# A two-layer mixer and expert trunk on eight cores: when routing runs inside a block, and what the GpSimd queue carries around it

**Profile.** One profiled execution on the slowest core, in us unless ns is written; L12 is line 12 of the kernel. 1 busy time (PEld: TensorE's weight loads), 2 busy tenths in 40 slices (PEclk: granted clock), 3 DMA queues, 4 the chain that ended last, 5 costly groups with the idle time before them and its releaser, 6 DMA issues.

```text
span 1899.8 us, 29666 instructions; the slowest of 8 cores (1859.6 to 1899.8 us)
## 1 busy us (share of the span) xinstructions
PE 1320.5 (70%) x9578; PEld 942.2 (50%) x9578; DVE 850.0 (45%) x2083; ACT 573.6 (30%) x887; POOL 653.5 (34%) x787
## 2 busy tenths in 40 slices
PE   3398998989516776884727999797961574687930
PEld 2276766766314443552415777575641343354620
DVE  3446555555641231341534766664465122222337
ACT  1054443434201221221122555352420121222325
POOL 3632324232414342352223333433242332343423
PEclk8699998988757887997867999898875687898975
DMA  6599775747698998989744656463659799998665
GB/s 139 112 131 127 144 130 68 110 68 127 117 129 210 217 204 217 210 175 191 137 146 78 116 124 142 66 123 68 118 98 159 162 224 209 217 220 199 124 193 214
DMA packets 65156, 283.08 MB, mean 149 GB/s; under 512 B 17501, under 2 KB 19029, under 8 KB 49612
## 3 DMA queue, kind: packets, MB, share of 16 engines
q0 software_dynamic: 34560, 164.11, 55.3%
q1 hardware_dynamic: 30156, 116.42, 19.1%
q10 hardware_dynamic: 256, 0.20, 0.0%
HBM read 333.82 MB, written 135.17 MB: 247 GB/s over the span
## 4 chain that ended last, share of the span: by engine, by line
PE 40%; DMA 24%; DVE 14%; issue 10%; POOL 5%; ACT 3%; another core or an unknown queue 2%; DVEq 1%; POOLq 0%; SPq 0%; ACTq 0%
DMA arena<-x1b,tcol 18%; PE ps L530 7%; PE ps L740 5%; DVE arena L1028 4%; PE ps L698 3%; PE ps L480 3%; PE ps L695 3%; PE ps L576 3%; PE ps L482 3%; PE ps L602 2%; DMA gd<-gab,idxs 2%; DVE rsc L1031 2%; PE ps L495 2%; POOL lnr L1552 2%
## 5 line engine op out<-in xcount | busy, mean ns | idle before, releaser
L1761 POOL DMA_INDIRECT x1d<-arena,tcol x96 | 154.3, 1607 | 387.9 <-ACT arena L972 307.4
L530 PE MATMUL ps<-arena 128*128 128x256 bf16 (+1 forms) x2108 | 235.7, 273 | 0.3 <-issue 0.3
L530 PEld LDWEIGHTS ps<-arena 128*128 128x128 bf16 x2108 | 202.1, 99 | 27.9 <-issue 0.5
L695 PE MATMUL ps<-arena 128*128 128x384 bf16 (+1 forms) x1024 | 169.8, 310 | 32.7 <-DVE arena L1031 18.3
L1031 DVE TENSOR_TENSOR arena<-arena,ps 128x384 bf16<-128x384 f32 x128 | 70.6, 554 | 223.1 <-PE ps L698 211.0
L698 PE MATMUL ps<-arena 128*128 128x384 bf16 (+1 forms) x1024 | 168.7, 309 | 1.5 <-issue 1.5
L683 PE MATMUL ps<-identb,arena 128*128 128x128 bf16 x768 | 63.3, 248 | 147.5 <-DMA arena<-x1b,tcol 147.5
L1552 POOL TENSOR_TENSOR lnr<-lnmv,mhalf 128x1 f32<-128x1 f32 x66 | 82.9, 1256 | 240.1 <-DVE lnmv L1024 209.2
L695 PEld LDWEIGHTS ps<-arena 128*128 128x128 bf16 x1024 | 101.0, 100 | 81.3 <-issue 37.7
L576 PE MATMUL ps<-arena 128*128 128x512 bf16 x528 | 128.7, 388 | 17.3 <-DVE arena L1028 15.6
L961 ACT ACTIVATE arena<-ps 128x384 f32<-128x384 f32 x128 | 62.9, 491 | 244.6 <-PE ps L695 232.8
(11 more groups left out here) (181 smaller groups left out, 2257.9 us busy)
## 6 DMA issues: line engine op xcount, KB each, us to landing
arena<-wst SPq DMA_DIRECT2D x48, 1024.0 KB, 19.2
x1d<-arena SPq DMA_DIRECT2D x33, 512.0 KB, 17.5
arena<-x1d SPq DMA_DIRECT2D x33, 512.0 KB, 8.1
wst<-w_gate POOLq DMA_DIRECT2D x16, 1024.0 KB, 13.6
wst<-w_up POOLq DMA_DIRECT2D x16, 1024.0 KB, 19.9
wst<-w_down POOLq DMA_DIRECT2D x16, 1024.0 KB, 28.4
arena<-w_gate POOLq DMA_DIRECT2D x16, 1024.0 KB, 20.1
arena<-w_up POOLq DMA_DIRECT2D x16, 1024.0 KB, 35.7
```

The costliest lines, as they stand in the source:

```text
L530: ins = pe.matmul(ps[:, bank, q * 256:q * 256 + n], M.Dk[cc][:, k, :], M.hb[b % 2][:, cc, k:k + n], start=k == 0, stop=k == CW - 1)
L695: ins = pe.matmul(ps[:, pg, 0:n], Wg[:, k, fc * 128:(fc + 1) * 128], xg[:, k, 0:n], start=k == 0, stop=k == 7)
L1761: pool.indirect_dma_start(out=x1d, out_offset=bass.IndirectOffsetOnAxis(ap=tcol[:, q:q + 1], axis=0), in_=yo_b[n % NYO], in_offset=None, b ...
```

**Old kernel.**

| what | before |
|---|---|
| time, median of 3 runs (lowest to highest) | 1900.84 us (1898.68 to 1901.86) |
| profiled execution, its own time / span of its slowest core | 1901.55 us / 1899.8 us |
| spans of the 8 cores | 1859.6 to 1899.8 us, granted clock 0.825 to 0.835 |
| busy: PE, DVE, ACT, POOL | 70%, 45%, 30%, 34% of the span |
| DMA of software queue 0 / hardware queue 1 | 164.11 MB, 55.3% / 116.42 MB, 19.1% of 16 engines' span |
| moved | 283.08 MB, mean 149 GB/s |
| stretch 130 to 430 us (mixer of layer 0) | PE busy 271.69 us, clock 0.93, DMA share 0.72 |
| stretch 500 to 940 us (experts of layer 0) | PE busy 277.24 us, clock 0.80, DMA share 0.94 |
| stretch 1000 to 1330 us (mixer of layer 1) | PE busy 289.42 us, clock 0.92, DMA share 0.55 |
| stretch 1400 to 1860 us (experts of layer 1) | PE busy 277.56 us, clock 0.79, DMA share 0.87 |

**Computes.**

```python
def hybrid_mixer(x, ...):
    z = jnp.einsum('bsd,df->bsf', x, w_in) + b_in                # 1024 -> 2048
    u, v, a, g = jnp.split(z, 4 parts of 512, axis=-1)
    y_a = gmlp_spatial_gating(gelu(u), gelu(v), ...)              # tril(W_s) inside chunks of 128
    y_b = conformer_conv(a, g, ...)                               # GLU, causal conv of 31, group norm, silu
    return jnp.einsum('bsf,fd->bsd', concat([y_a, y_b]), w_out) + b_out

def grouped_moe(x, w_router, router_bias, w_gate, w_up, w_down):
    scores = softmax(t @ w_router)                                # 16 experts, 4 groups of 4
    sel = (scores + router_bias).reshape(T, 4, 4)
    group = argmax(top_k(sel, 2)[0].sum(-1))                      # one group of the four
    expert = top-2 inside that group; gate = renormalised scores of the two
    h = silu(t @ w_gate[e]) * (t @ w_up[e]) * combine             # expert width 512
    return sum over the chosen experts of h @ w_down[e]

def reference(x, ...):
    for l in range(2):
        x = layer_norm(ALPHA * x + hybrid_mixer(x, ...), ln1_g[l], ln1_b[l])
        x = layer_norm(ALPHA * x + grouped_moe(x, ...), ln2_g[l], ln2_b[l])
    return x
```

**Patch.** Routing groups become (0), (1, 2, 3), (4, 5, 6), (7), (8), in place of (0), (1, 2), (3, 4), (5, 6), (7), (8). The chain's parts move inside the iteration: `route_a` behind the first `h_out`, `route_b` ahead of the residual, the count matmuls behind the output projection, `route_c` behind `v_norm`. Slots are written block by block, by the table `SLOTTED`, instead of group by group. The 24 conversions are spread as 3, 3, 4, 4, 4, 3, 3 over iterations 0 to 6, where they were 3 in each of iterations 0 to 7, and the first nine expert loads are issued earlier. At the start, block 1 is cast, transposed and copied ahead of block 0's projection work, conv matrix 2 is built by ScalarE, four mixer weights are issued early, and the token ids are written by doubling. In layer 0's expert stage two of the next layer's mixer weights are issued at expert 13 and the other four behind the last addition.

```diff
@@ -36,7 +36,11 @@
 BLOCKS = [(0, 1)] + [(1 + 2 * b, 2) for b in range(8)]
 NBLK = len(BLOCKS)
 LAST = NBLK - 1
-GROUPS = ((0,), (1, 2), (3, 4), (5, 6), (7,), (8,))
+GROUPS = ((0,), (1, 2, 3), (4, 5, 6), (7,), (8,))
+
+SLOTTED = {3: (0,), 6: (1, 2), 7: (3,), 9: (4, 5, 6), 10: (7,)}
+
+CONVERTED = (3, 3, 4, 4, 4, 3, 3)
 NX = 10
 
 
@@ -62,7 +66,7 @@
 for _family, _names in (("setup", "c_eps c_gseg c_ident c_utri g_ident g_pm01 ids pidx pm_ch pm_par pm_pidx pt_par pt_wsp pcol pcopy "
                                   "wmt ch brow rowf dk halo0 wsp xi0"),
                         ("route", "rx rexp eb cnt gab flag p_route tcol tcol_ p_gate"),
-                        ("final", "flv fmean fin fsum fsq flr"), ("xl", "fl"), ("gv", "vv"), ("sq", "gln gr gth sq"), ("p_u", "p_u p_v"), ("st", "st"), ("lv", "lv2"), ("lr", "lr2")):
+                        ("final", "flv fmean fin fsum fsq flr"), ("xl", "fl"), ("small_", "out"), ("fill", "gseg"), ("l1", "l2"), ("gv", "vv"), ("sq", "gln gr gth sq"), ("p_u", "p_u p_v"), ("st", "st"), ("lv", "lv2"), ("lr", "lr2")):
     for _name in _names.split():
         SHARED[_name] = _family
 
@@ -622,6 +626,9 @@
             def mixer(l):
                 groups = [g for g, bs in enumerate(GROUPS) if full(l, bs[0])]
                 for i in range(-2, LAST + 3):
+                    if l == 0 and i == -1:
+                        for j, t in tiles_of(1):
+                            tr(0, 1, j, t)
                     if blk(i + 1):
                         p_proj(l, i + 1, 0)
                     if full(l, i - 2):
@@ -642,10 +649,13 @@
                             v_proj(l, i, j)
                     if full(l, i - 1) and BLOCKS[i - 1][1] > 1:
                         out(l, i - 1, 1)
+                    for g in groups:
+                        if GROUPS[g][-1] + 2 == i:
+                            route(l, g)
                     if full(l, i):
                         u_proj(l, i, 0)
                         u_proj(l, i, 1)
-                    if blk(i + 2):
+                    if blk(i + 2) and (l, i) != (0, -1):
                         for j, t in tiles_of(i + 2):
                             tr(l, i + 2, j, t)
                     if full(l, i):
@@ -659,9 +669,6 @@
                     if full(l, i - 1) and BLOCKS[i - 1][1] > 1:
                         logits(l, i - 1, 0)
                         x32(l, i - 1, 1)
-                    for g in groups:
-                        if GROUPS[g][-1] + 2 == i:
-                            route(l, g)
                     if l == 0 and i == -2:
                         params_a(0)
 
@@ -889,6 +896,12 @@
                     act.wait_ge(*at("x2", l, i))
                 act.activation(out=M.xc[i % 2], in_=M.xt[i % NX], func=AF.Copy).then_inc(*on("xc", l, i))
 
+            def conv_matrix_2():
+                act.wait_ge(*at("pcopy", 0))
+                for k in range(CW):
+                    ins = act.activation(out=mixbuf[0].Dk[2][:, k, :], in_=cmat[:, :], func=AF.Copy, scale=cwc[:, 4 * k + 2:4 * k + 3])
+                ins.then_inc(*on("dk", 0, 2))
+
             def route_exp(l, g):
                 Q = Route(l, g)
                 act.wait_ge(*at("rx", l, g))
@@ -897,6 +910,9 @@
             def mixer(l):
                 groups = [g for g, bs in enumerate(GROUPS) if full(l, bs[0])]
                 for i in range(-2, LAST + 3):
+                    if l == 0 and i == -1:
+                        for j, _ in tiles_of(1):
+                            cast_x(0, 1, j)
                     if blk(i + 1):
                         tanh_h(l, i + 1, 0)
                         tanh_h(l, i + 1, 1)
@@ -913,7 +929,9 @@
                         rstd(l, i, 0)
                         for j, _ in tiles_of(i):
                             gelu_v(l, i, j)
-                    if blk(i + 2):
+                    if l == 0 and i == -1:
+                        conv_matrix_2()
+                    elif blk(i + 2):
                         for j, _ in tiles_of(i + 2):
                             cast_x(l, i + 2, j)
                     if full(l, i - 1):
@@ -1370,13 +1388,20 @@
                 groups = [g for g, bs in enumerate(GROUPS) if full(l, bs[0])]
                 for i in range(-2, LAST + 3):
                     if l == 0 and i == -2:
+                        evict_xT(0, 0, 0, 0)
                         params_a(0)
+                        conv_matrices(0, 0)
+                        for j, t in tiles_of(1):
+                            evict_xT(0, 1, j, t)
                     if full(l, i - 1):
                         gn_mul(l, i - 1, 1)
                     if blk(i + 1):
                         h_out(l, i + 1, 0)
                     if full(l, i - 2):
                         logits_out(l, i - 2, BLOCKS[i - 2][1] - 1)
+                    for g in groups:
+                        if GROUPS[g][-1] + 2 == i:
+                            route_a(l, g)
                     if blk(i + 1):
                         h_out(l, i + 1, 1)
                         h_out(l, i + 1, 2)
@@ -1385,17 +1410,17 @@
                     if blk(i + 1):
                         h_out(l, i + 1, 3)
                     if l == 0 and i == -1:
+                        conv_matrices(0, 1)
                         params_b(0)
                         pidx_copy()
-                        for cc in range(3):
-                            conv_matrices(0, cc)
                         rows_of_bias(0)
+                    if l == 1 and blk(i + 2):
+                        norm2(BLOCKS[i + 2][0])
                     for g in groups:
                         if GROUPS[g][-1] + 2 == i:
-                            route_a(l, g)
-                    if l == 1 and blk(i + 2):
-                        for j, t in tiles_of(i + 2):
-                            norm2(t)
+                            route_b(l, g)
+                    if l == 1 and blk(i + 2) and BLOCKS[i + 2][1] > 1:
+                        norm2(BLOCKS[i + 2][0] + 1)
                     if full(l, i - 1):
                         residual(l, i - 1, 0)
                         norm1(l, i - 1, 0)
@@ -1408,23 +1433,20 @@
                     if full(l, i):
                         for j, _ in tiles_of(i):
                             v_norm(l, i, j)
+                    for g in groups:
+                        if GROUPS[g][-1] + 2 == i:
+                            route_c(l, g)
                     if full(l, i - 1) and BLOCKS[i - 1][1] > 1:
                         norm1(l, i - 1, 1)
-                    if blk(i + 2) and l == 0:
+                    if 0 <= i and blk(i + 2) and l == 0:
                         for j, t in tiles_of(i + 2):
                             evict_xT(l, i + 2, j, t)
-                    for g in groups:
-                        if GROUPS[g][-1] + 2 == i:
-                            route_b(l, g)
                     if full(l, i):
                         gn_end(l, i, 0)
                         mix_add(l, i, 0)
                         mix_add(l, i, 1)
                     if full(l, i - 1) and BLOCKS[i - 1][1] > 1:
                         logits_out(l, i - 1, 0)
-                    for g in groups:
-                        if GROUPS[g][-1] + 2 == i:
-                            route_c(l, g)
                 counts(l)
 
             def experts(l):
@@ -1611,13 +1633,20 @@
                 ins.then_inc(*on("dk", 0, 3))
 
             def token_ids():
+
+                ids = [gab_a[l][:, :, :, 1] for l in range(DEPTH)]
                 pool.wait_ge(*at("pidx"))
-                for l in range(DEPTH):
-                    for b in range(NBLK):
-                        for j, i in tiles_of(b):
-                            ins = pool.tensor_scalar(out=gab_a[l][:, 2 * b + j, :, 1], in0=pidx[:, 0:1].to_broadcast([128, 2]),
-                                                     scalar1=i * 128.0, scalar2=None, op0=ALU.add)
-                ins.then_inc(*on("ids"))
+                pool.tensor_scalar(out=ids[0][:, 0, :], in0=pidx[:, 0:1].to_broadcast([128, 2]), scalar1=0.0, scalar2=None, op0=ALU.add)
+                for t in (2, 3):
+                    ins = pool.tensor_scalar(out=ids[0][:, t, :], in0=pidx[:, 0:1].to_broadcast([128, 2]),
+                                             scalar1=(t - 1) * 128.0, scalar2=None, op0=ALU.add)
+                ins.then_inc(*step("pool_own"))
+                for n in (2, 4, 8):
+                    pool.wait_ge(*now("pool_own"))
+                    pool.tensor_scalar(out=ids[0][:, 2 + n:2 + 2 * n, :], in0=ids[0][:, 2:2 + n, :], scalar1=n * 128.0, scalar2=None,
+                                       op0=ALU.add).then_inc(*step("pool_own"))
+                pool.wait_ge(*now("pool_own"))
+                pool.tensor_copy(out=ids[1][:, 2:, :], in_=ids[0][:, 2:, :]).then_inc(*on("ids"))
 
             def sigmoid_end(l, b, cc):
                 c0, n = cols(l, b)
@@ -1669,45 +1698,49 @@
```

(73 more changed lines are left out.)

**Forecast.** TensorE was taken to pace the mixers, setup work the start, the GpSimd DMA queue the expert stage. Terms 21 + 30 + 12 + 28 = 91 us, taken as 80, gave 1821 us, between 1790 and 1855.

**After the run.** New time over old: 0.9686, so faster.

The changed kernel takes 1838.85 us (median of 4 runs, 1834.39 to 1851.37) where the kernel before takes 1900.99 us: a ratio of 0.9686, 95% interval 0.9637 to 0.9734, or 62.1 us less. The profiled execution took 1834.39 us; its cores span 1791.7 to 1832.8 us, at granted clocks of 0.837 to 0.848.

The account below looks back on a forecast made before the run.

Parts of the forecast that it names:

- The four terms of the forecast: Opening 21 us, routing 30, block 7's routing leaving the tail 12, slot writes landing earlier 28; sum 91 us.
- The 11 us that were taken off for a head start waited for again: Expert stage, fed by transfers: part of a head start may be waited for again, so 80 us taken of 91.
- Opening: Kernel start: value projection at about 70 us instead of 91.27, 21 us less, all on the path.
- The price of a chain before: Mixer routing: TensorE idles 6.80 us, next convolution fills 13.21 us, about twice usual; up to 13 us, three times per layer.
- Routing in mid-block with longer chains: Mixers: two longer chains per layer remain, part behind the counts still delays additions; 15 us gained per layer, 30 in all.
- most of the chain's first part would fit VectorE's free time: Mixer routing: most of the first part fits the free time; in layer 1 the second normalization shares the gap.
- Block 7's routing leaving the tail: Mixer tails: block 7's routing leaves the tail, gaining 6 us per layer, 12 in all.
- Slot writes landing earlier: Tails: last slot writes land in about 8 us instead of 19.36 and 25.77; 11 and 17 gained, 28 in all.
- The way to the other side: Mixers: six-tile chains delay residuals, TensorE clock drops, conversions slow slot writes; opening's gain eaten, 1908 us; chance slower 0.03.

**Why the prediction was right in sum, and wrong in some of its steps.**

The forecast was 1821 us between 1790 and 1855; measured were 1838.85. The main cause of the gain is the shorter opening: with the new opening alone added to the kernel before, the time came to 0.9796 of it (0.9708 to 0.9884), and the start, up to the ScalarE square behind the first full block's convolution, was 29.5 us shorter on the mean of the cores, all of it kept to the end (32.9 us over the whole execution). Behind it come the routing, 18.4 us when it alone was added, and the earlier expert loads and conversions on GpSimd's queue, 9.6 us alone. The later mixer weights give 7.2 us net in one pair of executions, and their sign is open (below). The four make 68.1 us against 61.8 for the whole. One stretch alone, the additions of layer 0, took 337.6, 342.2 and 346.4 us in three kernels that don't differ in it, so the rest is within what single executions differ by.

That the time fell inside the range is in part luck. The four terms of the forecast (21, 30, 12 and 28 us) measured 29.6, 16.8, -9.0 and 17.3, together 54.7 of 91; another 7.1 us came from stretches that had no term. The 11 us that were taken off for a head start waited for again, and the width of the range, covered what the terms missed.

- **Opening (block 1 copied first, a conv matrix on ScalarE, weights early, token ids by doubling), forecast 21 us: right in its mechanism, too small.** It gave 29.6; block 1's projection started at 50.86 us instead of 69.75 and the value projection at 65.36 instead of 91.27. With the old id writes put back alone into the changed kernel 6.8 us came back, since there the 34 writes take 14.07 us (0.41 each) and not the 25.73 of before. In the kernel before, the first eight took 1.67 us each, just while VectorE built its conv matrices; the chain of work that ended last has the writes, the timeline of VectorE the matrices:

```profile
45.45 13.36 POOL gab L1618 x8
```

```profile
45.20 12.89 DVE L1031 TENSOR_TENSOR arena<-cmat,cwc 128x2048 bf16<-128x2048 f32 x6
```

The Trainium skill, "SBUF — State Buffer", section "SBUF: two separate sides", says that VectorE and GpSimd share one port pair, which is locked for a whole instruction when a VectorE operation reads two inputs from SBUF while a GpSimd operation reads SBUF too. The trace agrees: the matrices are such operations, about 2.15 us each (12.89 / 6), and eight writes took as long as six of them. Which of the copy, the matrices and the weights gives the other 22.8 us isn't shown.
- **The price of a chain before, up to 13 us three times per layer: too high, from a row read wrongly.** It was the wait of 6.80 us and a next convolution that "fills 13.21 us". That row of the chain of work names another core or an unknown queue. TensorE's own record of this convolution, in the timeline of the kernel before, is of usual length:

```profile
300.06 6.97 PE L530 MATMUL ps<-arena 128*128 128x256 bf16 x62
```

ScalarE went on only at 313.66 us on this core (7), and why isn't known: on all 8 cores the convolutions behind layer 0's chains of blocks 1 and 2 and of blocks 3 and 4 have records of 6.96 to 6.97 us, and on cores 0 to 4 ScalarE goes on within 0.5 us of their end. On the mean of the cores the steps from one square to the next that hold a chain took 29.0, 31.3 and 31.1 us in layer 0, against about 21 without: 8 to 10 us each.
- **Routing in mid-block with longer chains, forecast 15 us in each layer: right for layer 0 (13.7), wrong for layer 1 (3.1).** The failed step is that most of the chain's first part would fit VectorE's free time in layer 1 as well. There it runs from 1149.73 to 1159.5 us between two normalizations, the residual comes about 10 us late, TensorE waits 7.55 and 4.79 us, and the next convolution takes 9.34 us instead of 6.96. The step from one square to the next that holds the chain is 39.8 us on the mean of the cores instead of 23.9. In layer 0 it is 30.6 instead of 23.3: 4.69 us of waiting and a convolution of 9.39 us. What helps layer 1 is that only one chain is left with a projection behind it, where two were: with routing groups of two blocks in the same mid-block places its mixer took 335.3 us, against 322.1 with groups of three and 325.2 before (one execution each). In layer 0 the two weren't separated.
- **Block 7's routing leaving the tail, forecast 6 us gained per layer: wrong, and of the wrong sign.** The tails, from the square of block 8 to the last slot write, grew by 5.2 and 3.8 us, and by 5.2 and 3.7 with the routing alone added to the kernel before. In the last iterations no convolution of a next block gives VectorE free time. The chain stands in front of block 8's residual (456.15 us) and its end in front of the second norm, and TensorE waits 10.52 us for the transposed tile instead of 7.21. In the timelines of TensorE, of before:

```profile
522.28 3.56 PE L602 MATMUL ps<-wr,arena 128*128 128x16 f32 x16 [7.21 <-ACT arena L878]
```

and after:

```profile
457.63 1.89 PE L580 MATMUL ps<-arena 128*128 128x512 bf16 x8 [3.37 <-DVE arena L1046]
...
474.17 3.56 PE L606 MATMUL ps<-wr,arena 128*128 128x16 f32 x16 [10.52 <-ACT arena L885]
```

- **Slot writes landing earlier, forecast 28 us in both layers: right mechanism, too large.** The rows were those of the slowest core, 19.36 and 25.77 us. The mean over the cores is 14.9 and 16.0 before, 6.2 and 7.4 after: 17.3 us. With the earlier expert loads and conversions alone the landings were nearly as short (6.9 and 7.4), and of 16.6 us gained there 9.6 were left, since the additions behind them took 1.9 and 3.3 us longer. This is the discount that was feared for everything; the opening alone and the routing alone showed none.
- **Mixer weights behind the additions, counted as nothing: two effects were left out, and their net is open.** They leave room for layer 0's experts: 337.6 us of additions against 352.3 with the weights put back among them, though kernels that don't differ in this stretch spread by 9 us. At the start of layer 1 the loads of x beside them land after a median of 31.0 us instead of 7.4, and that stretch takes 85.5 us against 78.0. With the weights put back the kernel took 1834.80 and 1843.71 us, no more than the changed kernel, so the times show no gain.

The way to the other side, a loss by routing and clock that eats the opening's gain, didn't happen in the whole, but its mechanism is there: in layer 1 the six-tile chain holds the residual back and the convolution behind it takes 9.34 us. With routing groups of two blocks in mid-block, where this happens twice, layer 1's mixer was 13.2 us longer than in the changed kernel.

**What to carry to other kernels.**

In an engine-by-engine pipeline, a serial chain on a second engine should go where that engine waits for the matmuls, and fewer, longer chains are better than many short ones when each of them stops the matmul engine once (here a step of 39.8 us once with chains of six tiles, of 38.5 us twice with four). The free time must be looked up for every layer and for the last iterations apart: work that fits one block's gap may have no gap in a layer with one more normalization, or at the end, where no next convolution hides it. Small writes and loads at the start of a kernel are to be suspected on the path until shown otherwise; what was saved at the start here was kept to the end. A landing time read on the slowest core is no price for all of them, and a row of the chain that names an unknown queue is not to be read as work of an engine.

**What the runs showed of the hardware that was not expected.**

- In layer 0's mixer the granted clock of some cores is 0.77 to 0.81 for over 100 us, while TensorE is busy nearly without a gap (59.49 of 60 us), and 62 matmuls take 8.34 us instead of 6.96. In the window from 170 to 230 us this was so on all 8 cores with routing groups of two blocks in mid-block, on cores 0 to 3 with the 34 id writes put back, on cores 2 and 3 with the mixer weights back among the experts, and on no core of the kernel before, the changed kernel, or those with the opening, the routing or the earlier loads and conversions alone (0.91 to 1.00). The Trainium skill, "TensorE: Matmul & The Clock Gate", section "Seeing it yourself", names a third clock state beside 1.2 and 2.4 GHz, a peak-current limit at 13/16 (0.81) of the clock for a whole die. The level agrees; in the kernel with the mixer weights back only two cores of a die had it. Why one execution shows it and another doesn't stays open, and it is why layer 0's mixer of those three kernels is not to be compared to a microsecond.
- In one core of the changed kernel a single step of layer 0's mixer took 41.2 us instead of about 23.3, with TensorE idle for 18.48 us; no other core had it there. It alone adds 2.2 us to the mean of that mixer, 318.1 us.
